# Score levels of a recurrent head in two 64-column tiles in place of full 128 by 128 products

**Profiler page.** One profiled execution on the slowest core, in us unless ns is written; L12 is line 12 of the kernel. 1 busy time (PEld: TensorE's weight loads), 2 busy tenths in 40 slices (PEclk: granted clock), 3 DMA queues, 4 the chain that ended last, 5 costly groups with the idle time before them and its releaser, 6 DMA issues.

```text
span 2251.5 us, 27398 instructions
## 1 busy us (share of the span) xinstructions
PE 2095.2 (93%) x11043; PEld 1708.3 (76%) x11043; DVE 1363.3 (61%) x2277; ACT 776.9 (35%) x1169; POOL 0.2 (0%) x4
## 2 busy tenths in 40 slices
PE   6998988789999999699999999999999698999997
PEld 4876666567788787488888888888888586687876
DVE  5723667545636665577788778888877733433343
ACT  4354222533324433423333333333333333432233
POOL 0000000000000000000000000000000000000000
PEclk9999899989999999799999999999999799999998
DMA  4330111224535333121111111111111032122221
GB/s 145 94 93 29 57 57 57 85 75 150 168 94 155 95 93 98 38 63 51 48 56 48 49 56 48 57 48 47 47 57 56 10 112 66 45 86 85 84 76 46
DMA packets 286558, 164.57 MB, mean 73 GB/s; under 512 B 6268, under 2 KB 283362, under 8 KB 286434
## 3 DMA queue, kind: packets, MB, share of 16 engines
q1 hardware_dynamic: 286434, 162.83, 24.5%
HBM read 160.71 MB, written 2.10 MB: 72 GB/s over the span
## 4 chain that ended last, share of the span: by engine, by line
PE 75%; DVE 15%; ACT 4%; issue 4%; DMA 1%; SPq 0%; DVEq 0%; ACTq 0%
PE bank L467 17%; PE bank L469 17%; PE bank L468 17%; PE bank L801 3%; DVE KC L1782 2%; DVE MT L1809 2%; DVE QQ L1788 2%; DVE QC L1784 2%; PE bank L486 1%; PE bank L485 1%; PE bank L484 1%; PE bank L671 1%; PE bank L917 1%; PE bank L845 1%; PE bank L826 1%
## 5 line engine op out<-in xcount | busy, mean ns | idle before, releaser
L1398 DVE TENSOR_TENSOR wl<-stage,wh 128x1024 fp32r<-128x1024 f32 (+1 forms) x248 | 301.1, 1215 | 608.8 <-ACT wh L982 608.8
L467 PE MATMUL bank<-hh,wh 128*128 128x512 f32 x1408 | 578.7, 411 | 31.0 <-DVE hl L1419 14.9
L982 ACT ACTIVATE wh<-stage 128x1024 fp32r<-128x1024 f32 (+1 forms) x248 | 260.2, 1051 | 935.2 <-PE bank L469 554.2
L469 PE MATMUL bank<-hh,wl 128*128 128x512 f32 x1408 | 554.0, 394 | 0.0
L468 PE MATMUL bank<-hl,wh 128*128 128x512 f32 x1408 | 553.3, 393 | 0.0
L467 PEld LDWEIGHTS bank<-hh,wh 128*128 128x128 f32 x1408 | 267.0, 190 | 96.9 <-issue 37.3
L469 PEld LDWEIGHTS bank<-hh,wl 128*128 128x128 f32 x1408 | 266.7, 189 | 58.2
L468 PEld LDWEIGHTS bank<-hl,wh 128*128 128x128 f32 x1408 | 268.0, 190 | 48.0 <-issue 0.7
L467 PE MATMUL bank<-gh,wh 128*128 128x512 f32 x432 | 171.9, 398 | 17.2 <-DVE gl L1681 7.4
L468 PE MATMUL bank<-gl,wh 128*128 128x512 f32 x432 | 169.8, 393 | 0.0
L469 PE MATMUL bank<-gh,wl 128*128 128x512 f32 x432 | 169.7, 393 | 0.0
(11 more groups left out here) (315 smaller groups left out, 2801.3 us busy)
## 6 DMA issues: line engine op xcount, KB each, us to landing
stage<-in_hg_w_in SPq DMA_DIRECT2D x80, 512.0 KB, 3.7
stage<-in_ada_w SPq DMA_DIRECT2D x48, 512.0 KB, 3.7
stage<-in_w_up SPq DMA_DIRECT2D x44, 512.0 KB, 5.1
stage<-in_ft_w_in SPq DMA_DIRECT2D x32, 512.0 KB, 3.9
stage<-in_w_in SPq DMA_DIRECT2D x28, 512.0 KB, 3.8
stage<-in_w_down SPq DMA_DIRECT2D x16, 512.0 KB, 4.0
stage<-in_hg_w_out SPq DMA_DIRECT2D x16, 512.0 KB, 3.9
stage<-in_ft_w_out SPq DMA_DIRECT2D x16, 512.0 KB, 3.9
```

Source lines behind the costliest of these rows:

```text
L467: pe.matmul(bank[t % NLIN][:], wh[:, s, k, :], xh[:, k, :], start=a, stop=False)
L469: mm = pe.matmul(bank[t % NLIN][:], wl[:, s, k, :], xh[:, k, :], start=False, stop=b)
L982: do(A.activation(wh[:, l % NSPLIT, 0:nk, :], stage[:, u["slot"], 0:nk, :], ACT.Copy), "hi_ready")
L1398: do(X.tensor_tensor(wl[:, l % NSPLIT, 0:nk, :], stage[:, u["slot"], 0:nk, :], wh[:, l % NSPLIT, 0:nk, :].bitcast(F32), ALU.subtract), f"s ...
```

**Timings so far.**

| what | value |
|---|---|
| median of the runs | 2256.27 us |
| the profiled execution, its own time | 2253.23 us |
| its span in the profile | 2251.5 us |
| TensorE matmul busy | 2095.2 us (93%) |
| TensorE weight load busy (overlaps) | 1708.3 us (76%) |
| VectorE busy | 1363.3 us (61%) |
| ScalarE busy | 776.9 us (35%) |
| mean granted TensorE clock | 0.965 |
| line 801, matmul, 1024 instructions | 141.9 us, mean 283 ns |
| line 801, weight load, 1024 instructions | 132.1 us, mean 197 ns |

**Reference program.**

```python
def chunk_scan(q, k, v, g, s0):
    ...
        b = jnp.cumsum(gc, axis=-2)
        diff = b[..., :, None, :] - b[..., None, :, :]
        decay = jnp.exp(jnp.where(causal, diff, -jnp.inf))
        scores = jnp.einsum('bhtc,bhtsc,bhsc->bhts', qc, decay, kc)
        o = (jnp.einsum('bhts,bhsv->bhtv', scores, vc)
             + jnp.einsum('bhtc,bhcv->bhtv', qc * jnp.exp(b), S))
...
    o_lf, _ = chunk_scan(ql, kl[0], vl, gl[0], s_cf)
    o_lb, _ = chunk_scan(flip(ql), flip(kl[1]), flip(vl), flip(gl[1]), s_cb)
    y_lat = hgrn_readout(o_lf + flip(o_lb), zl, norm_g, w_out)
```

**Modification.** Each product of 128 keys by 128 queries becomes two products of 64 keys by 64 queries. The first writes partitions 0 to 63 of the bank and the second partitions 64 to 127. In levels 0 to 6 each takes the queries of its own half, in level 7 those of the other half. Half of the bank is then not written by a level; the mask selects nothing from it.

```diff
                 kc, qc = KC[:, li % 2, :], QC[:, li % 2, :]
+
                 for a in range(TT):
-                    mm = pe.matmul(b[:, a * P:(a + 1) * P], kc[:, a * P:(a + 1) * P], qc[:, a * P:(a + 1) * P],
-                                   start=True, stop=True)
+                    for j in range(2):
+                        keys = a * P + 64 * j
+                        to = a * P + 64 * (j if li < 7 else 1 - j)
+                        mm = pe.matmul(b[64 * j:64 * j + 64, to:to + 64], kc[:, keys:keys + 64], qc[:, to:to + 64],
+                                       start=True, stop=True)
                 mm.then_inc(S("lv_mm"), 1)
```

**After the run.** New time over old: 0.9951, so close to no change.

The changed kernel takes 2246.07 us (median of six runs, 2241.96 to 2248.7) against 2256.61 us for the kernel before, measured beside it. The ratio is 0.9951, 95% interval 0.9938 to 0.9964: about 10.5 us faster. The forecast was slower, 2277 us.

What follows compares the result with a forecast made beforehand. The prediction took TensorE to bound the recurrent stage. A level's 0.72 us of instructions plus 0.35 us for changing shape made 1.07 against 0.90 us; 0.17 by 128 levels is about +21 us: 2277 us, range 2242 to 2306.

Steps and rivals of the forecast that it cites:

- TensorE is the bound: Recurrent stage: TensorE is busy 783.12 of 809 us, so a level's cost goes almost whole into the end, 128 levels.
- A level costs 0.90 us: Kernel before, between projection products: starts 1.36 us apart, less two steps of about 0.23 us; near 0.11 us an instruction.
- Leaving the full shape and coming back: Both changes of shape around a level's tiled products: about 0.35 us a level together, estimated from load gaps and an exposed load.
- a gap of 0.41 us in the loads: Behind existing 32-column tiles: loads end by 230.37, the next comes at 230.78; read as the engine draining at a shape change.
- the pace inside the 1.07 us: Existing 32-column tiles, 16 passes of 256 queries in 1.07 us: taken as 0.045 us an instruction, 0.72 us for a level's 16.
- half of 0.11 us for an instruction and two at once: Changed level: each half-size instruction should need about 0.055 us; the saving depends on the two halves running at once.
- If 64-column loads follow each other serially: Slower case for the changed level: the loads do not overlap, 0.90 + 0.35 us a level, +45 us in all.
- The strongest way to the other side: Changed level, both halves and loads overlap fully: 8 steps of 0.055 us, 0.44 + 0.35 = 0.79 us, saves 14 us, 2242 us.
- faster: Whole kernel: chance 0.24 that the change makes it faster, against 0.15 for within 0.3% and 0.61 for slower.

**Why the prediction was wrong.**

The change made the kernel 0.5% faster (2256.61 to 2246.07 us); the forecast was 2277 us and slower. The main cause of the measured outcome: the two 64-column halves of each product, loads included, run at the same time, so the 16 half instructions of a level (8 pairs, 0.058 us a pair) take 0.46 us where 8 full ones took about 0.90 us, and of the 0.44 us saved 0.35 us are given back at the two changes of shape. What is left, 0.08 to 0.09 us a level, is over 128 levels the 10.5 us measured. With both halves put into one column tile the instructions followed each other at 0.058 us, a level cost 1.27 us and the kernel took 2291.35 us.

- *TensorE is the bound, so what a level costs it goes almost whole into the end.* Right for levels 1 to 5. Levels 6 and 7 wait for VectorE's masked copy; level 7 fell by only 0.02 us where levels 1 to 6 fell by 0.07 or more, and with both halves in one column tile 11 us of the added cost took the place of those waits.
- *A level costs 0.90 us.* Right: the median over 105 levels is 0.896 us.
- *Leaving the full shape and coming back costs about 0.35 us a level.* Right in size: 0.35 us is left in the changed kernel beside its products, and with one of the four blocks left full, moving it from the end of the level to between the tiled blocks, which makes a second way out and back with the same products, added 0.34 us a level and 34 us to the kernel (2255.61 to 2289.26 us). That the size fits is in part luck. The estimate rested on a gap of 0.41 us in the loads behind tiles that stream 256 queries; behind the tiles of 64 queries the loads stand idle for 0.07 us (1200.28 + 0.55 to 1200.90), and the 0.35 us is lost in four steps of 0.05 to 0.11 us around the tiled products. That a change of shape costs at all is what the Trainium skill says in "TensorEngine Tiling (Array Packing)", Key Properties: a change of tiling mode drains the engine. The traces agree, with weight loads that begin only 0.07 us before the last product of the other shape ends (1200.28 against 1200.35 us on the way in, 1200.90 against 1200.97 us on the way out).
- *Each instruction takes 0.045 us, "the pace inside the 1.07 us", so 16 take 0.72 us.* This step failed: they take 0.058 us a pair, 0.029 us each, 0.46 us in all. The pace came from column tiles of 32 columns that each stream 256 queries, four times the 64 queries of the change. There, by the start times, four start together every 0.216 us. That is about twice the 0.11 us of a full instruction of 128 queries, with twice the queries and a quarter of the columns, so the streams set the pace; it was carried over to a product whose stream is a quarter as long. The prediction had nearly the right figure in its own text, half of 0.11 us for an instruction and two at once, and did not use it for the likeliest case. The 0.26 us too much are 33 us over 128 levels; the forecast missed by 31 us.
- *If 64-column loads follow each other serially, a level costs 1.25 us and the kernel 45 us more.* That did not happen: loads of the two column tiles start 0.007 us apart. It is what the kernel does when both halves go to one column tile: loads at 0.058 us, a level at 1.27 us, 2291.35 us in all.
- *The strongest way to the other side: full overlap, 0.79 us a level, 2242 us.* This is what happened: 0.81 us and 2246.07 us. It was named with its time, but "faster" was given a chance of 0.24.

That the mean step of 0.029 us is two tiles side by side, and not the shortest step in which instructions can follow each other, is seen in the start times: the two of a pair are 0.007 us apart, and each tile keeps the 0.058 us that it has when it works alone. Not told apart: whether the load of 64 columns or the stream of 64 queries holds a tile at 0.058 us. A quarter of the 0.216 us of the tiles with 256 queries would be 0.054 us, an estimate for the stream that lies too near 0.058 us to tell.

**What to carry to other kernels.**

Count column tiles as two terms: the halves at half the full product's pace per instruction and side by side, and one price for each leaving of the full shape and return (here about 0.35 us). A burst of tiled products between full ones has to save more than that; here eight full passes of fp32 were just long enough, and making one block in four full again took nearly all the gain away (2255.61 us). A pace read from another shape's rows has to be scaled by what paced those rows.

**What the runs showed of the hardware.**

Tiled fp32 products of 64 columns and 64 queries follow each other at 0.058 us when they stay in one column tile. When they alternate between the two, each tile keeps its 0.058 us and the two start 0.007 us apart, so 16 loads took 0.55 us in place of 1.01 us. The Trainium skill's "TensorEngine Tiling (Array Packing)", Key Properties, says that different tiles can load weights and multiply in parallel; these numbers agree.

Leaving the 128-column shape for 64-column tiles and coming back cost 0.34 us: the same 14 instructions of a level took 0.92 us with the full block last and 1.26 us with it between tiled blocks.

An fp32 product of 128 keys gained next to nothing here from having 64 queries in place of 128: the level stayed at 0.90 us and the kernel at a ratio of 0.9987.
